# Sparse prompt attention: value products of the two key/value heads in 64 columns each, sums of exponentials on GpSimd, outputs left unturned

## The edit

The units are reordered so that the two key/value heads of a chunk follow each other. Values have 64 columns a head, and the products of both heads go to rows 0 to 63 and 64 to 127 of one PSUM bank. GpSimd adds up the exponentials of the chunks, VectorE inverts the sums that TensorE has spread with a matrix of ones, and the outputs stay with head dimensions on the partitions. The window copies are issued at every third unit. The merge and the sample attention read their weights and rows in the new order of heads.

```diff
-UNITS = [(i, g, c) for i in range(NT) for g in range(AKV) for c in range(i + 1)]
+UNITS = [(i, g, c) for i in range(NT) for c in range(i + 1) for g in range(AKV)]
 NU = len(UNITS)
 UNITS_TO = [sum(1 for u in UNITS if u[0] < i) for i in range(NT + 1)]
+NE = 6
+ADDS = [k for k, (i, g, c) in enumerate(UNITS) if (i == 0 or c) and not c == NT - 1]
+ADD_NO = {k: n + 1 for n, k in enumerate(ADDS)}
+ADDS_TO = [sum(1 for k in ADDS if k < UNITS_TO[i]) for i in range(NT + 1)]
...
-    for n in range(2 * NT):
-        done = UNITS_TO[n // 2] + (n % 2 + 1) * (n // 2 + 1) - 1
-        AUX[done + 3].append(("t", n // 2, n % 2))
-        AUX[done + 4].append(("o", n // 2, n % 2))
+    for i in range(NT):
+        done = UNITS_TO[i + 1] - 1 + (4 if i < NT - 1 else 2)
+        AUX[done].append(("d", i, 0))
+        AUX[done + 1].append(("f", i, 0))
     return first
...
-        v_ext = sb("v_ext", [P, NT, AKV, HD + 1])
+        v_a = sb("v_a", [P, NT, AKV * HD])
...
-        e_t = sb("e_t", [P, 4, 512])
+        e_t = sb("e_t", [P, NE, 512])
+        e_sum = sb("e_sum", [P, 2, AKV, 512])
+        ones = sb("ones_a", [P, HD])
...
-        o_t = sb("o_t", [P, 2, 512])
-        o_row = sb("o_row", [P, 2, 256])
-        rden = sb("rden_a", [P, 2, 4])
+        o_n = sb("o_n", [P, 512])
+        rden = sb("rden_a", [P, 512])
...
                 def exp(k):
                     act.wait_ge(s_sc, k + 1)
-                    if k >= 4:
-                        act.wait_ge(s_pv, k - 3)
-                    act.activation(e_t[:, k % 4, :], p_s[:, k % 2, :], ACT.Exp, scale=ATT_SCALE).then_inc(s_exp, 1)
-
-                def take_out(n):
-                    act.wait_ge(s_pv, last_of(n) + 1)
-                    if n >= 2:
-                        act.wait_ge(s_turn, TURN_AT[("t", n // 2 - 1, n % 2)] + 1)
-                    act.activation(o_t[0:HD + 1, n % 2, :], p_o[0:HD + 1, n % 2, :], ACT.Copy).then_inc(s_oT, 1)
+                    if k >= NE:
+                        act.wait_ge(s_pv, k - NE + 1)
+                        act.wait_ge(s_sum, ADD_NO[k - NE] if k - NE in ADD_NO else ADD_NO[k - NE + 2])
+                    act.activation(e_t[:, k % NE, :], p_s[:, k % 2, :], ACT.Exp, scale=ATT_SCALE).then_inc(s_exp, 1)
+
+                def out_high(i):
+                    act.wait_ge(s_on, i + 1)
+                    src, x = out_rows(o_n[:, :], i)
+                    act.activation(oa[0][:, :, x], src, ACT.Copy).then_inc(s_ohi, 1)
...
+                def add(k):
+                    i, g, c = UNITS[k]
+                    if k not in ADD_NO:
+                        return
+                    if c <= 1 and i >= 2:
+                        pool.wait_ge(s_turn, TURN_AT[("d", i - 2, 0)] + 1)
+                    pool.wait_ge(s_exp, k + 1)
+                    out, e = e_sum[:, i % 2, g, :], e_t[:, k % NE, :]
+                    if i == 0:
+                        pool.tensor_copy(out, e).then_inc(s_sum, 1)
+                        return
+                    if c >= 2:
+                        pool.wait_ge(s_sum, ADD_NO[k - 2])
+                    pool.tensor_tensor(out, e_t[:, (k - 2) % NE, :] if c == 1 else out, e, ALU.add).then_inc(s_sum, 1)
+
+                pool.memset(ones[:, :], 1.0)
...
-                for i in range(NT):
-                    copy_hi(i, 0)
-                    copy_hi(i, 1)
-                    for x in range(3 * i, 3 * i + 3):
-                        keep_window(x // DB, x % DB)
+                for t in FIRST_AUX:
+                    if t[0] == "q":
+                        copy_hi(t[1], t[2])
+                for k in range(NU):
+                    if k % 3 == 0:
+                        keep_window(k // 3 // DB, k // 3 % DB)
+                    for t in AUX[k]:
+                        if t[0] == "q":
+                            copy_hi(t[1], t[2])
+                    if k >= 1:
+                        add(k - 1)
+                add(NU - 1)
...
+                    if kind == "d":
+                        dve.reciprocal(rden[:, :], p_t[:, n % 2, :]).then_inc(s_tD, 1)
+                        dve.wait_ge(s_tD, TAKEN_D[n])
+                        dve.wait_ge(s_pv, UNITS_TO[i + 1])
+                        dve.tensor_tensor(o_n[:, :], p_o[:, i % 2, :], rden[:, :], ALU.mult).then_inc(s_on, 1)
                         return
...
+                def out_low(i):
+                    dve.wait_ge(s_ohi, i + 1)
+                    src, x = out_rows(o_n[:, :], i)
+                    dve.tensor_tensor(oa[1][:, :, x], src, oa[0][:, :, x].bitcast(F32), ALU.subtract).then_inc(s_olo, 1)
...
-                    elif kind == "t":
-                        pe.wait_ge(s_oT, 2 * i + c + 1)
-                        for h in range(4):
-                            m = pe.transpose(p_t[:, n % 2, h * P:h * P + HD + 1], o_t[0:HD + 1, c, h * P:(h + 1) * P], ident[0:HD + 1, 0:HD + 1])
                     else:
-                        pe.wait_ge(s_tD, TAKEN_D[TURN_AT[("t", i, c)]])
-                        for x in range(2):
-                            m = pe.transpose(p_t[:, n % 2, x * P:(x + 1) * P], o_row[:, c, x * P:(x + 1) * P], ident[:, :])
+                        pe.wait_ge(s_sum, ADDS_TO[i + 1])
+                        rest = [e_t[:, k % NE, :] for k in (NU - 2, NU - 1)] if i == NT - 1 else []
+                        if rest:
+                            pe.wait_ge(s_exp, NU)
+                        for g in range(AKV):
+                            m = pe.matmul(p_t[g * HD:(g + 1) * HD, n % 2, :], ones[:, :], e_sum[:, i % 2, g, :], start=True, stop=not rest)
+                        for g in range(len(rest)):
+                            m = pe.matmul(p_t[g * HD:(g + 1) * HD, n % 2, :], ones[:, :], rest[g], start=False, stop=True)
                     m.then_inc(s_turn, 1)
...
-                    i, g, c = UNITS[k]
-                    n = 2 * i + g
-                    pe.wait_ge(s_exp, k + 1)
+                    i, _, c = UNITS[k]
+                    pe.wait_ge(s_exp, k + AKV)
                     if c == 0:
                         pe.wait_ge(s_v[i % 2], 16 * (i // 2 + 1))
                         if i >= 1:
                             pe.wait_ge(s_v[(i - 1) % 2], 16 * ((i - 1) // 2 + 1))
-                        if n >= 2:
-                            pe.wait_ge(s_oT, n - 1)
-                    pe.matmul(p_o[0:HD + 1, n % 2, :], v_ext[:, c, g, :], e_t[:, k % 4, :], start=(c == 0), stop=(c == i)).then_inc(s_pv, 1)
+                        if i >= 2:
+                            pe.wait_ge(s_on, i - 1)
+                    for g in range(AKV):
+                        e = slice(g * HD, (g + 1) * HD)
+                        pe.matmul(p_o[e, i % 2, :], v_a[:, c, e], e_t[:, (k + g) % NE, :], start=(c == 0), stop=(c == i)).then_inc(s_pv, 1)
...
                     if k < NU:
                         scores(k)
+                    if k % 2 and 0 <= k - 3 < NU:
+                        values(k - 3)
                     for t in AUX[k]:
                         if t[0] == "max":
                             maxes(t[1], t[2])
-                        else:
+                        elif t[0] != "f":
                             turn(t)
-                    if 0 <= k - 2 < NU:
-                        values(k - 2)
...
-                sp.dma_start(o_row[:, :], d["o_s"]).then_inc(s_orow, 16)
+                by_pair = o_row[:, :].rearrange("r (h g e) -> r h g e", h=4, g=AKV)
+                for g in range(AKV):
+                    sp.dma_start(by_pair[:, :, g, :], d["o_s"][:, 256 * g:256 * g + 256].rearrange("r (h e) -> r h e", h=4)).then_inc(s_orow, 16)
...
-                        sp.dma_start(w_raw[:, m % 2, 0:4, :], d["w_br_a"][0, :, cols].rearrange("(k p) c -> p k c", p=P)).then_inc(s_w[m % 2], 16)
+                        for g in range(AKV):
+                            heads = d["w_br_a"][0, 256 * g:256 * g + 256, cols].rearrange("(h e) c -> e h c", h=4)
+                            sp.dma_start(w_raw[g * HD:(g + 1) * HD, m % 2, 0:4, :], heads).then_inc(s_w[m % 2], 16)
```

More of the change, by code:

```diff
@@ L1457, in fill_aux @@
             AUX[a + min(b - a - 1, x * span // len(jobs))].append(job)
-    for n in range(2 * NT):
-        done = UNITS_TO[n // 2] + (n % 2 + 1) * (n // 2 + 1) - 1
-        AUX[done + 3].append(("t", n // 2, n % 2))
-        AUX[done + 4].append(("o", n // 2, n % 2))
+    for i in range(NT):
+        done = UNITS_TO[i + 1] - 1 + (4 if i < NT - 1 else 2)
+        AUX[done].append(("d", i, 0))
+        AUX[done + 1].append(("f", i, 0))
     return first
 FIRST_AUX = fill_aux()
-TURN_KINDS_A = ("tri", "q", "k", "b", "o")
-TURN_KINDS_D = ("q", "k", "n", "t", "o")
-TURN_ORDER = [t for jobs in [FIRST_AUX] + AUX for t in jobs if t[0] != "max"]
+TURN_KINDS_A = ("tri", "q", "k", "b")
+TURN_KINDS_D = ("q", "k", "n", "d")
+TURN_ORDER = [t for jobs in [FIRST_AUX] + AUX for t in jobs if t[0] not in ("max", "f")]
 TURN_AT = {t: n for n, t in enumerate(TURN_ORDER)}
@@ L1530, in attend_sparse, with out_rows @@
```

(43 more changed lines are left out.)

## The program it belongs to

```python
s = jnp.einsum('bqhgd,bqkhd->bqhgk', qg, k_sel).astype(jnp.float32) * ATTN_SCALE
s = jnp.where(valid[:, :, None, None, :], s, -jnp.inf)
p = jax.nn.softmax(s, axis=-1)
o = jnp.einsum('bqhgk,bqkhd->bqhgd', p.astype(v_sel.dtype), v_sel)
...
y = jax.nn.sigmoid(gate_a) * (o_a @ w_br_a_l) + jax.nn.sigmoid(gate_b) * (o_b @ w_br_b_l)
```

## Where the time went without the edit

| what | value |
|---|---|
| time, median of three runs (lowest, highest) | 2179.99 us (2172.45, 2188.25) |
| the profiled execution: own time, span | 2187.04 us, 2185.3 us |
| TensorE busy over the span | 2027.0 us (93%) |
| 880 to 1065 us, the block of the change: PE, DVE, ACT, POOL busy | 163.06, 83.90, 70.60, 15.84 us |
| 880 to 1065 us: granted clock, DMA share | 0.94, 0.60 |
| L1616, ACT exponential, 128x512, one | 597 ns |
| L1764, PE turns out of `o_t`, x64, busy | 6.9 us |
| L1768, PE turns out of `o_row`, x32, busy | 6.3 us |
| L1712, DVE maxima of 128x512, x48, busy | 32.3 us |
| L765, POOL add of 128x512 float32 in another block, one | 1287 ns |

### Profiler output for the unedited kernel

The page is one execution under the profiler, slowest core; times in us unless marked ns, Lnnn a source line. Parts: engine busy times, 40 slices in busy tenths (PEclk is TensorE's granted clock), DMA queues, the critical chain, the costliest instruction groups (busy, mean ns, idle before and its releaser), DMA issues. The chain is left out here.

```text
span 2185.3 us, 35149 instructions
## 1 busy us (share of the span) xinstructions
PE 2027.0 (93%) x13531; PEld 1850.8 (85%) x13531; DVE 1282.0 (59%) x2470; ACT 718.0 (33%) x1478; POOL 579.9 (27%) x671
## 2 busy tenths in 40 slices
PE   6999899999999786889779989999999999999997
PEld 6878788999996675555469989899999999999997
DVE  5049999998770342554337323677676676653535
ACT  5233222112220554334322124563233233332523
POOL 5786646678970001100100120120000000301000
PEclk9999999999999887799889998899999999999999
DMA  5022132346744613784336202012222222534434
GB/s 177 15 86 77 64 93 69 103 154 196 238 150 149 230 55 85 239 282 157 98 117 203 68 20 89 10 56 69 84 81 72 84 80 73 197 120 153 135 90 138
DMA packets 227162, 254.16 MB, mean 116 GB/s; under 512 B 51684, under 2 KB 209540, under 8 KB 226484
## 3 DMA queue, kind: packets, MB, share of 16 engines
q1 hardware_dynamic: 192292, 170.92, 25.9%
q0 software_dynamic: 8080, 51.13, 6.5%
q10 hardware_dynamic: 26624, 29.87, 3.9%
HBM read 205.18 MB, written 74.00 MB: 128 GB/s over the span
## 5 line engine op out<-in xcount | busy, mean ns | idle before, releaser
L955 PE MATMUL pz<-w_hi,n_hi 128*128 128x384 f32 (+2 forms) x720 | 246.5, 342 | 1.7 <-ACT z L537 1.0
L955 PE MATMUL pz<-w_hi,n_lo 128*128 128x384 f32 (+2 forms) x720 | 240.5, 334 | 0.0
L955 PE MATMUL pz<-w_lo,n_hi 128*128 128x384 f32 (+2 forms) x720 | 240.5, 334 | 0.0
L862 DVE MATCH_REPLACE8 sel<-m,sel 128x1024 f32<-128x1024 f32 (+4 forms) x224 | 205.4, 922 | 0.0
L859 DVE MAX8 m<-sel 128x8 f32<-128x1024 f32 (+4 forms) x224 | 197.6, 926 | 0.2
L3575 PE MATMUL p_c<-n_t_hi,blk 128*128 128x264 f32 x1120 | 191.3, 285 | 1.8 <-DVE blk L3292 1.8
L3575 PEld LDWEIGHTS p_c<-n_t_hi,blk 128*128 128x128 f32 x1120 | 159.0, 188 | 2.0 <-issue 2.0
L955 PEld LDWEIGHTS pz<-w_hi,n_hi 128*128 128x128 f32 x720 | 138.8, 193 | 24.5 <-issue 21.3
L3575 PE MATMUL p_c<-mix_hi,blk 128*128 128x264 f32 x816 | 141.1, 285 | 0.0
L955 PEld LDWEIGHTS pz<-w_lo,n_hi 128*128 128x128 f32 x720 | 138.9, 193 | 0.0
L955 PEld LDWEIGHTS pz<-w_hi,n_lo 128*128 128x128 f32 x720 | 138.8, 193 | 0.0
(11 more groups left out here) (485 smaller groups left out, 5265.6 us busy)
## 6 DMA issues: line engine op xcount, KB each, us to landing
w_raw<-in_w_in SPq DMA_DIRECT2D x26, 768.0 KB, 4.8
blk_raw<-in_w_ffn_in SPq DMA_DIRECT2D x72, 256.0 KB, 2.9
relu<-z_qb SPq DMA_DIRECT2D x24, 512.0 KB, 4.8
blk_raw<-in_w_ffn_out SPq DMA_DIRECT2D x58, 192.0 KB, 2.5
z_b<-z ACTq DMA_DIRECT2D x48, 192.0 KB, 1.9
gates<-z ACTq DMA_DIRECT2D x48, 176.0 KB, 3.1
gate<-gates SPq DMA_DIRECT2D x24, 352.0 KB, 3.4
out_new_win_sample<-in_cache_win_kv POOLq DMA_DIRECT2D x8, 1016.0 KB
```

Of the source, the lines that this page charges most:

```text
L862: dve.match_replace(out=sel[0:r, o:o + n], in_to_replace=m8[0:r, u, :], in_values=sel[0:r, o:o + n], imm_value=PICKED).then_inc(s_rep, 1)
L955: m = pe.matmul(out, tokens(a, k, i), b[:, n % 2, k, 0:w], start=(k == 0 and p == 0), stop=(k == KC - 1 and p == 2))
```

## Timing with the edit

New time over old: 1.0076, so slower.

The change was meant to shorten one block and made the kernel slower: 2199.17 us median (2188.47 to 2204.51) against 2179.99 us, ratio 1.0076 with a 95% interval of 1.0045 to 1.0107. Both medians are of seven runs, not of three as the description of the metric says. The forecast was 2167 us, in a range that ended at 2182 us.

What follows compares the result with a forecast made beforehand. TensorE sets the block's pace: savings of 31 and 6 us less 8 and 3 us end it about 26 us earlier, but the wait for window copies leaves about 13 us, giving 2167 us, between 2150 and 2182 us.

Steps and rivals of the forecast that it cites:

- The work on VectorE and ScalarE about balances.: In the changed block, work added to and taken from VectorE and ScalarE about cancels; no time gained or lost.
- Side-by-side products save 31 us of TensorE: Value products of both heads run at once in separate column groups, saving 2 times 0.22 us in 72 units, 31 us.
- Turns of the outputs save 6 us: TensorE's 96 turns of the outputs go, some 6 us after paying for the new products with ones.
- a loss of 8 us to the maxima: 8 us taken back in the block's tiles where VectorE's row maxima then come last.
- 3 us at the end: 3 us taken back for the sums at the end of the block's last tile.
- Late copies: Eight window copies from unit 48 take 52 us, landing near 1051 us after TensorE's 1038; block gains about 13 us.
- GpSimd's additions as the strongest way to slower: GpSimd's 56 additions hold back exponentials' buffers, copies land about 1070 us, time about 2190 us; slower by over 1%: 0.07.

## Afterwards

### Why the prediction was wrong

The forecast was 2167 us, at most 2182 us; the kernel took 2199.17 us and before 2179.99 us. The main cause of the slower kernel is one instruction: VectorE's reciprocal of 128x512, 3.36 us in each of eight tiles. With a copy put in its place, all else of the change kept, the block took 196.7 us and not 214.9 us, and the ratio to the kernel before went from 1.0076 to 0.9996. The second cause is the late issue of the window copies: with them issued as before, the block took 206.0 us, 8.9 us less. Both edits together give 182.6 us, 19.9 us below the 202.5 us before, and a ratio of 0.9932.

- **"The work on VectorE and ScalarE about balances." This is the step that failed.** The sum had no term for the inversion of 128x512 in place of 128x4. ScalarE's busy time in the block fell from 74.1 to 64.0 us, but VectorE's rose from 91.8 to 113.2 us, 26.9 us of it reciprocals. The trace of before had several sizes of it, from which the price could be read:

```profile
L1682 DVE RECIPROCAL rden_a<-pa_t 128x4 f32<-128x4 f32 x16 | 2.9, 180 | 26.9 <-PE pa_t L1764 26.6
...
L804 DVE RECIPROCAL stat<-stat 128x1 f32<-128x1 f32 x8 | 1.3, 164 | 3.1 <-ACT stat L515 3.1
...
L2011 DVE RECIPROCAL tot<-tot 128x16 f32<-128x16 f32 x2 | 0.5, 252 | 0.1
L2201 DVE RECIPROCAL root<-root 128x8 f32<-128x8 f32 x2 | 0.4, 194 | 0.4 <-ACT root L2207 0.4
```

  From 1 to 16 columns it grows by 88 ns, 5.9 ns a column; 512 columns would be about 3.2 us by this estimate, against 3.36 us measured. That it comes so near is in part luck: the row of 128x8, 194 ns, gives 4.3 ns a column below it and 7.3 above. The change replaced 16 reciprocals of 4 columns (2.9 us) by 8 of 512 because the sums are spread over the partitions before they are inverted. The Trainium skill, "VectorE: DVE Perf Modes", section "First, the fixed hardware budget", says that the reciprocal is an iterated division with a repeat count of 8; the trace agrees in so far as the reciprocal took 3358 ns and a multiplication of the same shape 691 ns, a factor of 4.9. How the steps add up to this time no run here shows.
- **An engine with idle time still passed all of it on.** VectorE was idle for over 100 us of the block. But a reciprocal stands in its program in front of row maxima whose two PSUM buffers TensorE needs: TensorE's waits for one went from 8.8 to 18.6 us in all, the longest from 0.9 to 3.6 us. With the window copies issued as before, replacing the reciprocal by a copy took 23.4 us off the block, and these waits fell from 18.7 to 9.2 us, the longest to 0.9 us. With the reciprocal kept, moving ScalarE's and VectorE's split of the outputs three units later took away 15 of ScalarE's 22.4 us of waiting and nothing off the block (207.2 against 206.0 us).
- **Side-by-side products save 31 us of TensorE: held.** With the reciprocal replaced and the copies early, the block took 28.0 us more when the two heads' products ran one after another (210.6 against 182.6 us). The Trainium skill, "TensorEngine Tiling (Array Packing)", section "When to Use Tiling", gives stationary operands of up to 64 columns twofold column tiling; the trace agrees, four records in 1.0 us and not in 1.9.
- **Turns of the outputs save 6 us, a loss of 8 us to the maxima and 3 us at the end: not tested apart, and together short by 3 us.** The three make a loss of 5 us in the forecast. With the reciprocal replaced, the copies early and the products one after another, the block took 210.6 us, 8.1 us more than the 202.5 us before. So the gain was 28.0 less 8.1, or 19.9 us, where the forecast for TensorE was 31 less 5, or 26 us. Where the 8.1 us lie is partly visible: in the last tile of that kernel a pair of units takes 3.46 us, and two units took 3.11 us before, with the same ten records of matmuls. Which part the pairwise order has in these 0.35 us, and which the switch between full and half columns, no run shows.
- **Late copies: the wait was foreseen, and so was the time of the copies.** The prediction let eight copies of 2048 KB take 52 us from the 48th unit on, land 13 us after TensorE's end, and so leave a gain of 13 us for the block. With the reciprocal replaced by a copy and the late issue kept, the eight took 50 us from the first issue to the end of traffic, which was 12 us after TensorE's last matmul. But the next block started another 6 us later, and the block was 5.8 us shorter than before, not 13. Against the same kernel with early copies (182.6 us) the late issue cost 14.1 us. In the change as it is, the reciprocals hid half of that: from the last VectorE instruction to the next block 7.4 us were left.
- **GpSimd's additions as the strongest way to slower: wrong path, though nearly the right end.** The prediction named a way to 2190 us: the additions hold the exponentials back, the 48th unit comes no earlier than before, and the copies land late. The copies from this unit on did come no earlier (156.4 us into the block; before, the unit's exponential ran at 156.1 us), but the reciprocal did it: with a copy in its place they came at 140.6 us. Cutting the additions to 8 columns moved the block by 3.4 us, to 211.5 us, and part of that lies in where the block's start is marked; replacing the reciprocal moved it by 18.1 us.

### What to carry to other kernels

Price an operation by its own rows at two sizes and the slope between them, not by a neighbour of the same shape or by its small form; a reciprocal that moves from one number a row to every element is a new cost. When a change takes load off the engine that sets the pace, look at what it adds to the engines that feed it buffers, since an instruction of 3 us in their order can be a wait of 3 us even if they are idle half the time. Work that must be done by the end of a block belongs early in it, and a copy of fixed length does not shrink with the compute around it.

### What the hardware showed that I had not expected

- After the last data of a DRAM-to-DRAM copy, the block did not end for over 5 us: traffic was zero from 1060 to 1065 us, and the next block began at 1065.35 us. With the reciprocal replaced by a copy it was 6 us, from 1039 to 1045.02 us. With the copies issued early the next block began 0.88 us after the last VectorE instruction, so the gap belongs to the copies. The Trainium skill, "DMA: Bandwidth & Descriptors", section "Anatomy of one DMA — SWDGE (gpsimd) path", says that the completion waits until the last byte is confirmed in the target memory, and that this makes up most of a fixed cost of about 2 us; the gap here is longer, and the measurement decides. No run here shows what the rest of it is.
- The mean granted clock of the block went with TensorE's busy share of it: 0.90 at 85% before, 0.85 at 76% after, 0.95 at 87% with the products one after another. From 1058 to 1065 us, with TensorE idle, the rows show 0.50, the lower of the clock's two levels (1.2 of 2.4 GHz). So a part of the differences between the kernels can be clock and not work; how much was not measured apart.
